# Gates stores cut in quarters and moved two chunks back in SyncE's order

### What is the reference?

```python
def peer_ffn(h, w_q, keys, u_tab, v_tab):        # tables: 16384 experts x 1024
    q = (h @ w_q)...reshape(bn, t, PEER_HEADS, 2, PEER_HALF)
    s = jnp.einsum('bthcd,hckd->bthck', q, keys)
    s_top, i_top = lax.top_k(s, PEER_TOPK)
    ...
    best_s, pos = lax.top_k(cand_s, PEER_TOPK)
    idx = jnp.take_along_axis(cand_i, pos, axis=-1)
    gates = jax.nn.softmax(best_s, axis=-1)
    ...
    def experts(args):
        hh, ii, gg = args
        pre = jnp.einsum('ced,cd->ce', jnp.take(u_tab, ii, axis=0), hh)
        act = jax.nn.gelu(pre.astype(jnp.float32), approximate=False).astype(hh.dtype)
        return jnp.einsum('ce,ced->cd', act * gg, jnp.take(v_tab, ii, axis=0))
```

### Which lines change?

A store is cut in four, each of 8 of the 32 rows of groups of keys (512 KB). The first quarter stands 16 positions (two chunks) later in SyncE's order than the store did, the others 8 positions apart, so that a weight load lies between two of them. Only the first quarter waits for the copy of the group. The counts of the semaphore `stored` are four times as high. Quarters whose place lies past the last position are issued after the loop.

```diff
--- before.py
+++ after.py
@@ -909,7 +909,7 @@
     PARTS = P // X if X else 0
     tag = f"g{layer}"
     K = TOPK
-    STAGE_G = STAGE_T // 4
+    STAGE_G, PARTS_G, BEHIND = STAGE_T // 4, 4, 2 * KC
     EQ, OJ, W, AB = 3, 2, SPLIT + 1, 4
     ONES_AT, APART_AT, SCALE_AT, TURN_AT, END_AT = 18, (12, 11), (10, 9), 20, 24
     dots = S * P + X
@@ -1173,7 +1173,7 @@
             @block.scalar
             def _(act):
                 for x in range(2):
-                    act.sem_inc(stored[x], 16)
+                    act.sem_inc(stored[x], 16 * PARTS_G)
                 for x in range(AB):
                     act.sem_inc(spilled[x], 16)
 
@@ -1213,7 +1213,7 @@
                 def store_group(g):
                     s, x = g // STAGE_G, g % STAGE_G
                     if x == 0:
-                        act.wait_ge(stored[s % 2], 16 * (s // 2 + 1))
+                        act.wait_ge(stored[s % 2], 16 * PARTS_G * (s // 2 + 1))
                     act.wait_ge(g_mm, g + 1)
                     act.activation(stage[:, s % 2, :, 4 * x:4 * x + 4],
                                    t.psum[:, 4 + g % 2, :].rearrange("p (t j) -> p j t", j=NKEYS),
@@ -1294,11 +1294,18 @@
                     name, x = ("peer_u", c) if c < NKEYS else ("peer_v", c - NKEYS)
                     t.load(sp, t.a[f"{name}{layer}"][x], c, c % RAW, RAW, None)
 
-                def store(g):
+                def store(g, y):
+
+
                     s = g // STAGE_G
-                    sp.wait_ge(g_cp, g + 1)
-                    sp.dma_start(g_dram[:, :, s].rearrange("g i x -> i g x"),
-                                 stage[:, s % 2].rearrange("p (g j) t -> p g (j t)", j=QUAD)).then_inc(stored[s % 2], 16)
+                    if y == 0:
+                        sp.wait_ge(g_cp, g + 1)
+                    n = GROUPS // PARTS_G
+                    sp.dma_start(g_dram[y * n:(y + 1) * n, :, s].rearrange("g i x -> i g x"),
+                                 stage[:, s % 2, y * n * QUAD:(y + 1) * n * QUAD].rearrange(
+                                     "p (g j) t -> p g (j t)", j=QUAD)).then_inc(stored[s % 2], 16)
+                store_at = {at(g) + 4 + BEHIND + y * KC: (g, y) for g in range(STAGE_G - 1, groups, STAGE_G)
+                            for y in range(PARTS_G)}
                 for p in range(END):
                     if p % KC == 0:
                         load(p // KC + RAW)
@@ -1309,16 +1316,16 @@
                             rows, cols = slice(x * X, (x + 1) * X), slice(x * n, (x + 1) * n)
                             sp.dma_start(idx[rows, S, 0:n], few_idx[0:X, cols]).then_inc(few_in, 16)
                             sp.dma_start(weight[rows, S, 0:n], few_gate[0:X, cols]).then_inc(few_in, 16)
-                    g = group_at.get(p - 4, 0)
-                    if g % STAGE_G == STAGE_G - 1:
-                        store(g)
-                if at(groups - 1) + 4 >= END:
-                    store(groups - 1)
+                    if p in store_at:
+                        store(*store_at[p])
+                for p in sorted(store_at):
+                    if p >= END:
+                        store(*store_at[p])
                 n = Td // STAGE_T
                 for x in range(AB):
                     sp.wait_ge(spilled[x], 16 * (NKEYS // AB + 1))
                 for x in range(2):
-                    sp.wait_ge(stored[x], 16 * ((n + 1 - x) // 2 + 1))
+                    sp.wait_ge(stored[x], 16 * PARTS_G * ((n + 1 - x) // 2 + 1))
         t.wide, t.more = 2, []
         t.count_rows(dots, UBUF)
         t.end_stage(NKEYS, RAW)
```

### What does the profiler show before the change?

How to read it: one execution, slowest core, us unless ns; L and a number is a source line. 1 busy time by engine, 2 the same in 40 slices (tenths; PEclk the granted TensorE clock), 3 DMA queues, 4 the chain that set the end, 5 groups by cost and what they waited for, 6 DMA issues and landing times. The chain is left out here.

```text
span 4036.8 us, 62214 instructions
## 1 busy us (share of the span) xinstructions
PE 3707.5 (92%) x20734; PEld 3237.6 (80%) x20734; DVE 3179.1 (79%) x5860; ACT 2005.9 (50%) x3715; POOL 1218.2 (30%) x969
## 2 busy tenths in 40 slices
PE   7997988999999899999989999688888898899998
PEld 4886877888888788888867777567888888799997
DVE  5997789988876588888885766678977766688887
ACT  3123336888888522222235555334587877233333
POOL 1332213333333344444432222131332222233231
PEclk9998999999999999999999999798999999899999
DMA  5451137999999899999961222223798999999996
GB/s 219 163 162 58 52 115 252 342 356 344 347 345 355 312 400 385 388 384 384 390 250 60 89 90 79 74 84 93 254 312 296 314 306 310 332 374 373 373 373 235
DMA packets 421134, 1052.08 MB, mean 261 GB/s; under 512 B 35908, under 2 KB 180292, under 8 KB 415940
## 3 DMA queue, kind: packets, MB, share of 16 engines
q1 hardware_dynamic: 259648, 539.80, 38.3%
q0 software_dynamic: 119808, 436.26, 29.1%
q10 hardware_dynamic: 41472, 73.42, 5.0%
HBM read 933.97 MB, written 115.34 MB: 260 GB/s over the span
## 5 line engine op out<-in xcount | busy, mean ns | idle before, releaser
L143 ACT ACTIVATE w_hi<-w_raw 128x1024 fp32r<-128x1024 f32 x536 | 568.1, 1060 | 1158.9 <-PE psum L1435 828.2
L175 PE MATMUL psum<-h_hi,w_hi 128*128 128x512 f32 (+1 forms) x2208 | 857.8, 389 | 98.4 <-PEq L758 31.8
L176 PE MATMUL psum<-h_lo,w_hi 128*128 128x512 f32 (+1 forms) x2208 | 827.7, 375 | 0.0
L177 PE MATMUL psum<-h_hi,w_lo 128*128 128x512 f32 (+1 forms) x2208 | 824.6, 373 | 0.0
L1433 PE MATMUL psum<-a_hie,w_hi 128*128 128x512 f32 (+1 forms) x2048 | 739.0, 361 | 44.8 <-DVE a_loe L1522 44.8
L1286 POOL DMA_INDIRECT u_rowsg<-in_peer_u_rows,expert_idx x416 | 462.7, 1112 | 1051.4 <-DVE u_rowsg L1017 922.0
L154 DVE TENSOR_TENSOR w_lo<-w_raw,w_hi 128x1024 fp32r<-128x1024 f32 x424 | 519.0, 1224 | 325.3 <-ACT w_hi L143 304.0
L1435 PE MATMUL psum<-a_hie,w_lo 128*128 128x512 f32 (+1 forms) x2048 | 731.7, 357 | 0.0
L1434 PE MATMUL psum<-a_loe,w_hi 128*128 128x512 f32 (+1 forms) x2048 | 731.4, 357 | 0.0
L1414 POOL DMA_INDIRECT v_rowse<-in_peer_v,expert_idx x416 | 452.5, 1088 | 752.4 <-DVE row_sume L1531 739.5
L154 POOL TENSOR_TENSOR w_lo<-w_raw,w_hi 128x1024 fp32r<-128x1024 f32 x116 | 295.1, 2544 | 914.5 <-ACT w_hi L143 914.5
(11 more groups left out here) (287 smaller groups left out, 5580.0 us busy)
## 6 DMA issues: line engine op xcount, KB each, us to landing
w_raw<-in_peer_u SPq DMA_DIRECT2D x256, 512.0 KB, 5.9
w_raw<-in_peer_v SPq DMA_DIRECT2D x256, 512.0 KB, 5.8
gates<-stageg SPq DMA_DIRECT2D x27, 2048.0 KB, 16.5
acts<-act_gg ACTq DMA_DIRECT2D x128, 256.0 KB, 6.1
gte<-gates SPq DMA_DIRECT2D x32, 1024.0 KB, 8.4
act_fe<-acts SPq DMA_DIRECT2D x128, 256.0 KB, 6.6
ada_rows<-in_ada_rows SPq DMA_DIRECT2D x48, 512.0 KB, 3.8
acts<-act_gg ACTq DMA_DIRECT2D x128, 176.0 KB, 4.7
```

The source lines that it names most:

```text
L143: act.activation(self.weights(s)[0], self.raw[:, slot, :], ACT.Copy).then_inc(self.hi_done, 1)
L175: pe.matmul(out, wh, hi[:, k], start=(k == 0), stop=False)
L176: pe.matmul(out, wh, lo[:, k], start=False, stop=False)
L177: last = pe.matmul(out, wl, hi[:, k], start=False, stop=(k == KC - 1))
```

### How fast was the old version?

| what | value |
|---|---|
| time, median of 3 | 4036.46 us |
| profiled execution, its time | 4038.56 us |
| its span | 4036.8 us |
| busy: PE, DVE, ACT, POOL | 92%, 79%, 50%, 30% |
| mean granted TensorE clock | 0.968 |
| gates stores: number, size, median to landing | 27, 2048 KB, 16.5 us |
| weight loads in the gates stages: number, size, median to landing | 256, 512 KB, 5.9 us |
| SyncE's waits ahead of the 27 gates stores, for the copies into the staging tile | 235.1 us |
| moved in slices 8 to 12 of 40 (layer 0's gates stage) | 342 to 356 GB/s |

### Faster or slower?

Change in run time: -1.3%.

The time went from 4036.66 us (median, 4 runs) to 3985.57 us (3984.18 to 3987.0, 4 runs): 51.1 us less, ratio 0.9873 with a 95% interval of 0.9857 to 0.9888. The profiled execution took 3985.04 us.

The account below looks back on a forecast made before the run. Layer 1's gates stage was taken as held by ScalarE, waiting for weight tiles behind stores: 64.0 x 5/6 + 2 = 55 us, so 4036.5 - 55 = 3981 us, 8 in 10 between 3964 and 4008.

Parts of the forecast that it names:

- The stall: Layer 1's gates stage: ScalarE stands still for a weight tile once per store; 64.0 us in 11 waits.
- The 2 us for layer 0: Layer 0's gates stage: waits of 6.2 and 3.5 us, mostly hidden by TensorE's queue; 2 us taken as gain.
- the sixth taken off: Layer 1's 64.0 us of waits: only 5/6 counted as gain, as TensorE and VectorE take over part of the time.
- the GELU done at 3101.41 us: ScalarE in layer 1: GELU done at 3101.41 us, next split at 3107.47, after 5.62 us of idle time.
- two conditions: SyncE's queue: weight loads held until the group is copied, then lying behind 2 MB that take 16.5 us to land.
- The quarter's cost: Load behind a quarter: some 4 us (16.5 / 4) plus the usual 6 us, against about four chunks.
- the three more of each store: SyncE: the quarters cost three more issues of 0.4 us per store, in time that it has.
- about 340 GB/s: DMA engines: busy 0.91 at 307 GB/s; a stage shorter by a tenth asks about 340, which should just fit.
- The way to a slower time: Full queues, small packets: every load pays 0.3 us over 250 chunks, 75 us against 55, ending at 4056 us; slower 0.03.

### Why was the prediction right?

- **What bounded the kernel.** The prediction said that layer 1's gates stage is held by ScalarE, which stands still once for each store of the gates until a weight tile has landed. The stall was as it said, and it is the main cause of the result: before the change these waits were 64.0 us in 11 times, after it none is left, and the stage got 54.3 us shorter where the whole program got 53.5 us shorter in its profile (51.1 by the timed medians). Outside the stalls ScalarE was not the limit: from 3090 to 3140 us before the change it was busy 40.0 us and TensorE 44.3. The stall reached TensorE through the tiles that ScalarE makes behind the late split. It had made one by 3111.24 us, and TensorE's next product, of a group of gates, began at 3111.34 after 4.18 us of idle time.
- **The sum.** Five sixths of the 64.0 us of waits in layer 1 and 2 us in layer 0 made 55 us, for 3981 us. Measured were 54.3 us in layer 1's stage, 0.85 of the wait. The 2 us for layer 0, whose chunks are longer and whose waits had been 9.7 us in all, didn't show: its stage got 0.8 us shorter, and with the four quarters back to back, where the waits there were 13.4 us, it was as short (837.7 us against 838.3). The time is 3985.57 us, inside the range of 3964 to 4008. That the factor came out so near is in part luck: no row stood behind the sixth taken off, and the 54.3 us are 42.5 us less idle time of TensorE and 11.8 us less busy time, which the prediction did not name.
- **A row read a little wrong.** The prediction has the GELU done at 3101.41 us. That is its start; it was done at 3101.86, and the idle time of 5.62 us counts from there. The argument does not change.
- **Why the wait goes.** The prediction named two conditions, the weight loads on SyncE held until the group of gates is copied, and 2 MB ahead of them in the queue, and let the change remove both. It did not say that removing one would do. The runs show that the stall was the sum of the two against one slack. With the store whole but two chunks back the kernel took 3986.62 us; with quarters and loads between, but at the old place, 3985.74 us; with both, 3985.57. Neither is a cost alone: at the old place with loads between the quarters SyncE still stood still 236.6 us for the copies, and two chunks back the whole 2 MB still lay ahead of a load. Both together gave no more because either alone had left only 7.3 and 10.9 us of the 64.0 to win; in the changed kernel TensorE is busy 46.1 to 50.0 us of each 50 from 2990 to 3390 us.
- **How much slack.** A load issued behind the store at the old place has two chunks, about 10 us, until its tile is wanted, and in the period read before the change its split began 15.8 us after that issue (3091.66 to 3107.47), at the end of 5.62 us of idle time: 15.8 - 5.62 leaves 10.2 us of slack. Behind the 11 stores of layer 1 this load took 14.7 to 18.8 us to land, and in seven of them its tile was wanted after 10.2. With the whole store one chunk back the kernel took 4001.4 us, with 23.5 us of the wait left; two chunks back the wait was 7.3 us. It dwindles with the place and does not jump. The load of that period on SyncE's queue before the change, its landing, and TensorE's product behind the stall:

```profile
3091.66 7.52 SPq L138 DMA_DIRECT2D w_raw<-in_peer_u  x1
...
DMA to landing us min/median/max: 15.8/15.8/15.8
...
3111.34 1.84 PE L1161 MATMUL psum<-ojg,eq_ig 128*128 128x128 f32 x8 [4.18 <-issue]
```

- **The quarter's cost.** The prediction took 4 us for the quarter ahead of a load (16.5 / 4) and 6 for the load, against a slack of four chunks. In the period read after the change, the four loads behind the quarters took 8.8, 10.7, 10.7 and 9.3 us to land, so this sum held, and their tiles were wanted 14.7 to 18.5 us after the issue. A quarter by itself is not the 4 us: it takes 10.1 us from issue to landing where the whole store took 16.5, as loads and other quarters are under way with it.
- **SyncE's issues were mis-sized.** The prediction put the three more of each store at 0.4 us each. In the changed kernel one takes up to 2.3 us (median 0.47). It cost nothing, and SyncE even got time back, which the prediction overlooked: before the change the issue of the load right behind a whole store took long, 6.1 to 11.5 us behind the 11 stores of layer 1 (7.52 in the line above), and after it the issues of that layer's loads take up to 3.2 us.
- **The DMA engines.** The prediction forecast about 340 GB/s for a stage shorter by a tenth and that this would just fit. The stage got 7.8% shorter, and the trace after shows 330 to 354 GB/s from 3040 to 3190 us, at a busy share of 0.96 to 1.00. The way to a slower time, by which the small packets of the quarters slow every transfer, did not come: with the four quarters back to back at the old place the kernel took 4037.63 us, ratio 1.0007 to before. Its packets were no smaller either: a quarter is written in the same pieces of 512 bytes, and the packets of the queue with the stores (q1) rose only from 259648 to 260944. The Trainium skill, "DMA: Bandwidth & Descriptors", section "Rules for kernel authors", asks for at least 1 MiB in a transfer for the highest bandwidth. By that rule 512 KB quarters would lose something; the runs show no loss beside the other transfers of this stage.
- **The clock.** Part of the saving is TensorE's: its busy time fell from 3707.5 to 3695.1 us for the same 20734 matmuls. The prediction did not name it. Before the change, TensorE was idle up to 3111.34 us in one stall; from 3112 to 3114 its granted clock was 0.50, the lower level of 1.2 GHz, and from 3116 on 1.00. Of the nine stretches of 50 us from 2940 to 3390 us, three had a granted clock of 1.00 before and seven have it after.

### What carries over to other kernels?

A store and the loads of a pipeline in one queue share one account: from the moment a load could be issued to the moment its tile is wanted there is a slack, and the time that the issuing engine waits ahead of the store and the time that the store's bytes take are both paid from it. Either moving the store to where its data are ready when the queue gets to it, or letting loads go between its pieces, may be enough; here each alone gave about 50 us and both together no more, so the one that is simpler to write will do. Cutting the store without letting anything in between gave nothing. The same stores cost nothing clear of scatter in the layer with the longer chunk, so measure the wait where the chunk is shortest.

### What did the hardware show that was not expected?

- An issue on SyncE's queue can hold SyncE for many microseconds when much is outstanding ahead of it, and which issue pays depends on the order. Before the change a store's own issue took 0.39 to 0.40 us, and that of the load right behind it 6.1 to 11.5 us in layer 1. In the changed kernel, no store's issue takes over 2.3 us and a load's in that layer takes up to 3.2. With four quarters back to back a quarter's takes up to 6.7 us (median 1.2), and in three periods read, the four quarters of one store together took from 6.6 to 8.8 us. With loads between quarters at the old place, a load's takes up to 8.1 us. Why is not shown; the trace only gives the length.
- The DMA engines reached a busy share of 0.96 and more in 50 us stretches of layer 1, at 330 to 364 GB/s, in the changed kernel and in those with only one of its parts, and splits waited for loads no more than 11 us in all there. A load's median landing in layer 1's stage (2930 to 3340 us) was 6.1 us in the changed kernel, against 6.4 before the change.
